# A conditioned hybrid decoder layer on 8 cores: modulation weights multiplied unsplit, attention in quadrants, paired weight transfers, and a rearranged second norm

## The edit

- A modulation chunk is multiplied as it arrives, in plain float32, with two matmuls of 32 stationary columns, each in one of four column groups of the array (`tile_position`). It gets no `whi` and no `wlo`. The rest of the stream is split as before.
- The weights lie in pairs in memory: one transfer brings two chunks (8 KB in a row for each partition), into a ring of 8 pairs. `whi` has 5 buffers, not 6.
- The order of the stream: 18 modulation units at the front, not 20, with the value and key chunks spread between them; three stand among the gates, one ahead of `w_o`, one behind it, and the last within and behind the last down unit.
- `xM` and its norm are gone; the own rows are copied from the normed window. Summing squares and scaling move from GpSimd to VectorE. The sample's key and value products move from TensorE to VectorE.
- Attention: tokens are put in four quadrants of 32 rows by position modulo 4, scores of a head take one bank of 512 columns, bias and mask are added by matmuls from small tables, and heads are scored in pairs.
- Second norm: scale and shift are applied behind the transpose, per channel, on VectorE and ScalarE; the transposes begin 9 chunks behind `w_o`, not 18. The convolution state of the FFN comes in one transfer, and its rows leave in one.
- At the end the last gate multiplies after the last modulation unit, and the rest of the output is computed ahead of it.

```diff
-RAW = 11
-HI = 6
+RAW = 16
+HI = 5
 
 ADA_COL = (0, 4, 1, 5, 2, 6, 3, 7, *range(8, 24))
-VA_BEFORE = (30, 38, 47, 54, 63, 70, 80, 87)
-K_BEFORE = (94, 101, 107, 113, 119, 125, 131, 137)
-KV0_BEFORE = (145, 147, 149, 151, 153, 155, 157, 159)
+VA_BEFORE = (28, 36, 44, 52, 60, 68, 76, 81)
+K_BEFORE = (85, 91, 97, 102, 107, 112, 117, 122)
+KV0_BEFORE = (128, 130, 132, 134, 136, 138, 140, 142)
+FRONT = 18
+AT_GATE = (0, 3, 6)
+TAIL_AT = (17, 19)
+DVE_SOFT, ACT_EXP, PE_TURN, ACT_PROB, PE_VAL, DVE_OUT, PE_O, ACT_O = 3, 5, 7, 9, 11, 14, 17, 19
+MOD_ACT = (1, 6)
+MOD_PE = (5, 10)
+MOD_DVE = (9, 14)
+MOD_GAIN = 7
...
         s += unit(kind, 0)
     for u in range(12):
+        if u in AT_GATE:
+            s += unit("ada", FRONT + AT_GATE.index(u))
         s += unit("gate", u)
     for u in range(4):
         s += unit("bra", u, 2) + unit("brb", u, 2) + unit("brc", u, 1)
-    s += unit("ada", 20)
+    s += unit("ada", 21)
     for u in range(4):
         s += unit("wo", u)
-    s += unit("ada", 21) + unit("ada", 22) + unit("ada", 23)
+    s += unit("ada", 22)
     for u in range(2 * FC):
         s += unit("up", u)
-    for u in range(4):
+    for u in range(3):
         s += unit("down", u, 2 * FC)
+    last = unit("ada", 23)
+    for q, chunk in enumerate(unit("down", 3, 2 * FC)):
+        if q in TAIL_AT:
+            s.append(last.pop(0))
+        s.append(chunk)
+    s += last
     return s
 
 
 STREAM = schedule()
...
+SPLIT, SPLITS_BY = [], []
+for _n, _chunk in enumerate(STREAM):
+    SPLITS_BY.append(len(SPLIT))
+    if _chunk[0] != "ada":
+        SPLIT.append(_n)
...
+    return chunks.reshape(NCH // 2, 2, P, CW).transpose(0, 2, 1, 3)
...
+    raw2 = [place(f"raw2_{i}", [P, 2, CW]) for i in range(RAW // 2)]
+    raw = [raw2[i // 2][:, i % 2, :] for i in range(RAW)]
...
-    H2_T = WO3 + 18
+    H2_T = WO3 + 9
...
-        def scores(h):
+        def scores(p):
 
             pe.wait_ge(qT_out, 2)
             pe.wait_ge(ks_out, 1)
             pe.wait_ge(ks_in, 16)
             pe.wait_ge(km_set, 1)
-            for bank in S:
+            pe.wait_ge(bias_in, 16 * 6)
+            both = [(S[e], e, 2 * p + e, slice(e * DH, (e + 1) * DH)) for e in range(2)]
+            add = lambda out, x, y: pe.matmul(out, x, y, start=False, stop=False, skip_group_check=True)
+            for bank, e, h, rows in both:
                 claim(bank, f"s{h}")
+                pe.matmul(bank.ap[:, 256:512], spread, tb12[:, h, :], start=True, stop=False, skip_group_check=True)
+                add(bank.ap, kmb[:, 512:512 + P], kmb[:, 0:512])
+            for c in range(4):
+                for bank, e, h, rows in both:
+                    add(bank.ap[32 * c:32 * c + 32, 0:256], spread[:, 32 * c:32 * c + 32], tb0[:, h, c:c + 256])
+            for bank, e, h, rows in both:
+                add(bank.ap[:, 0:S0], q_p[rows, p, :], kT0[rows, p, :])
+            for g in (1, 2):
+                for c in range(4):
+                    for bank, e, h, rows in both:
+                        add(bank.ap[32 * c:32 * c + 32, 128 + 128 * g:256 + 128 * g], q_p[rows, 2 * g + p, 32 * c:32 * c + 32],
+                            kT[rows, 2 * g + p - 2, 128 * (3 - c):128 * (4 - c)])
...
+                pe.wait_ge(raw_in[n % RAW // 2], 16 * (n // RAW + 1))
                 if n == 0:
-                    pe.wait_ge(c_lo, 1)
-                dst = MOD[u % 2].ap[0:4, :]
+                    pe.wait_ge(set_up, 2)
+                    keep_warm(WARM_FIRST)
+                    pe.wait_ge(c_set, 1)
+                if n < WARM_TO:
+                    keep_warm(WARM)
                 if q == 0:
-                    claim(MOD[u % 2], f"ada{u}")
+                    claim(MOD[u], f"ada{u}")
                 for i in range(2):
                     k = 2 * q + i
-                    pe.matmul(dst, cS[:, k, :], part(hi, i, 512), start=k == 0, stop=False)
-                    t = pe.matmul(dst, cS[:, k, :], part(lo, i, 512), start=False, stop=k == KD - 1)
-            elif kind == "k":
+                    group = slice(k % 4 * ML, (k % 4 + 1) * ML)
+                    t = pe.matmul(MOD[u].ap[group, :], cZ[:, k, :], part(raw[n % RAW], i, 512), start=k < 4, stop=k >= KD - 4,
+                                  tile_position=(0, k % 4 * ML))
+                t.then_inc(w_used, 1)
+                continue
+            m = SPLITS_BY[n]
+            pe.wait_ge(w_lo, m + 1)
+            hi, lo = whi[m % HI], wlo[n % RAW]
+            if kind == "k":
 
                 if q == 0:
-                    for bank in (*K_BANK[u], T):
+                    for bank in K_BANK[u]:
                         claim(bank, f"k{u}")
...
-                sp.wait_ge(w_used, n - RAW + 1)
-            sp.dma_start(raw[n % RAW], a["weights"][n]).then_inc(raw_in[n % RAW], 16)
+        for m in range(NCH // 2):
+            slot = m % (RAW // 2)
+            if 2 * m >= RAW:
+                sp.wait_ge(w_used, 2 * m - RAW + 2)
+            sp.dma_start(raw2[slot], a["weights"][m]).then_inc(raw_in[slot], 16)
 
         for j in range(4):
...
-        gp.dma_start(xM, a["xM"]).then_inc(xm_in, 16)
...
-        def normalize(i):
-
-            part = xW[:, 4 * i:4 * i + 4, :]
-            gp.tensor_tensor(part, part, rsb[:, 0:SEQ].unsqueeze(1).to_broadcast([P, 4, SEQ]), ALU.mult).then_inc(xw_norm, 1)
-
...
+        for dst, src, part in ((hMh, hWh, 0), (hMl, hWl, 1)):
+            gp.tensor_copy(dst[:, :, 0:TOK], src[:, :, TOK - 1::-1]).then_inc(hm_set, 1)
+            gp.tensor_copy(dst[:, :, TOK:SMP], src[:, :, 0:SMP - TOK]).then_inc(hm_set, 1)
+            gp.tensor_copy(dst[:, :, SMP:NR], hs[:, :, part:part + 1]).then_inc(hm_set, 1)
...
         gp.dma_start(kmask, a["kmask"]).then_inc(km_in, 16)
-        for h in range(HG):
-            for g0, n, w in ((0, 1, 256), (1, 2, 512)):
-                rows = bass.AP(d_bias.tensor, (h * G + g0) * BW, [[1, SMP], [BW, n], [1, w]])
-                dst = bias[0:SMP, h, SEG0[g0]:SEG0[g0] + n * w].rearrange("p (g n) -> p g n", n=w)
-                gp.dma_start(dst, rows).then_inc(bias_in, 16)
-                gp.dma_start(bias[SMP:NR, h, SEG0[g0]:SEG0[g0] + n * w].rearrange("p (g n) -> p g n", n=w),
-                             d_bias[h:h + 1, g0:g0 + n, RW:RW + w]).then_inc(bias_in, 16)
-        gp.dma_start(k_s[:, :, 0:NK], a["k_cache"]).then_inc(ks_in, 16)
+        gp.wait_ge(hm_set, 6)
+        rows_of = lambda at0, *pattern: bass.AP(d_bias.tensor, at0, [*pattern])
+        gp.dma_start(tb0[0:SLOTS, :, 0:NB0], rows_of(BT0, [4, SLOTS], [BW, HG], [1, NB0])).then_inc(bias_in, 16)
+        gp.dma_start(tb0[SLOTS:SLOTS + 1, :, 0:NB0], rows_of(BS0, [0, 1], [BW, HG], [1, NB0])).then_inc(bias_in, 16)
+        for g, (bt, bs) in enumerate(((BT1, BS1), (BT2, BS2))):
+            gp.dma_start(tb12[0:SLOTS, :, g * P:(g + 1) * P], rows_of(bt, [1, SLOTS], [BW, HG], [1, P])).then_inc(bias_in, 16)
...
-            gp.wait_ge(h2_pre, j + 1)
-            add(merged[:, cols], merged[:, cols], shift2[:, cols]).then_inc(h2_done, 1)
...
             if k % 4 == 0:
                 act.wait_ge(hs_pre, i + 1)
-                act.wait_ge(xw_norm, i + 1)
                 act.copy(hs[:, k:k + 4, 0], xs_h[:, k:k + 4]).then_inc(hs_hi, 1)
-            act.activation(xW[:, k, :], xW[:, k, :], ACT.Identity, bias=modc[:, k, 0:1], scale=coef[:, k, 0:1]).then_inc(h_pre, 1)
             act.wait_ge(h_pre, k + 1)
-            act.copy(hWh[:, k, :], xW[:, k, :]).then_inc(h_hi, 1)
-
-        def hm_high():
...
         def exp(h):
             act.wait_ge(s_soft, h + 1)
-            act.activation(sc, sc, ACT.Exp, bias=stats[:, 4 + h:5 + h], accum_out=stats[:, 8 + h:9 + h]).then_inc(s_exp, 1)
+            act.activation(sc[h % 2], S[h % 2].ap[0:AROWS, :], ACT.Exp, bias=a_stats[:, 4 + h:5 + h],
+                           accum_out=a_stats[:, 8 + h:9 + h]).then_inc(s_exp, 1)
+            act.wait_ge(s_exp, h + 1)
+            act.sem_inc(S[h % 2].free, 1)
...
+            if STREAM[n][0] != "ada":
+                m = SPLITS_BY[n]
+                act.wait_ge(raw_in[n % RAW // 2], 16 * (n // RAW + 1))
+                if m >= HI:
+                    act.wait_ge(w_used, SPLIT[m - HI] + 1)
...
+        def square_sums(i):
+            part = sqW[:, 4 * i:4 * i + 4, :]
+            dve.wait_ge(sq_done, 2 + i)
+            dve.tensor_tensor(part[:, 0:2, :], part[:, 0:2, :], part[:, 2:4, :], ALU.add).then_inc(sq_half, 1)
+            dve.wait_ge(sq_half, i + 1)
+            dve.tensor_tensor(part[:, 0, :], part[:, 0, :], part[:, 1, :], ALU.add).then_inc(sq_sum, 1)
...
-        def mod_low(u):
-            dve.wait_ge(mod_hi, u - 7)
-            if u == 8:
-                dve.wait_ge(sel_set, 1)
-            dve.tensor_tensor(mod_hl[ML:ML + 5, :], mod_sum[u % 2], mod_hl[0:5, :], ALU.subtract).then_inc(mod_lo, 1)
...
+        def gain_row(u):
+
+            first, gate, ready = (8, gate1, gain_in) if u < 12 else (20, gate2, gain3_in)
```

(143 more changed lines are left out.)

795 lines of the change are left out of this document (416 added, 379 removed).

## The program it belongs to

```python
mod = (jax.nn.silu(c) @ w_ada + b_ada).reshape(nb, N_MOD, 1, D_MODEL)      # D_MODEL 2048, N_MOD 6
h = rms_norm(x, norm_g[0]) * (1 + mod[:, 1]) + mod[:, 0]
q, k, v, p, gb, gc, hc, gl = jnp.split(h @ w_in, SPLITS, axis=-1)          # 12 heads of 64 in 3 groups
# dilated attention per group (windows 128/512/2048, dilation 1/4/16, 128 keys), relative bias:
s_ = jnp.where(valid, q @ k * ATTN_SCALE + bias, NEG_INF)
m = jnp.max(s_); p = jnp.exp(s_ - m); l = jnp.sum(p); o = (p / l) @ v      # groups weighted by softmax of m + log(l)
br_c = combine_groups(outs, lses).reshape(nb, t, ATTN_OUT) @ w_attn_br
br_a = (pooled(p) @ w_pool_grp * pool_scale) @ w_pool_br
br_b = (gb * causal_dwconv(gc * hc, conv_w)) @ w_conv_br
merged = gates[:, :, 0] * br_a + gates[:, :, 1] * br_b + gates[:, :, 2] * br_c
x = x + mod[:, 2] * rms_norm(merged @ w_o, norm_g[1])
h2 = rms_norm(x, norm_g[2]) * (1 + mod[:, 4]) + mod[:, 3]
uc = causal_dwconv(h2 @ w_up, ffn_conv_w)                                  # D_FF 5632
f = (jax.nn.gelu(uc[..., :D_FF], approximate=True) * uc[..., D_FF:]) @ w_down
x = x + mod[:, 5] * rms_norm(f, norm_g[3])
```

## The kernel as it stood

| what | before |
|---|---|
| time, median of 3 runs | 1236.41 us (1222.01 to 1238.22) |
| profiled execution: span of the slowest core | 1236.3 us (cores: 1216.2 to 1236.3) |
| TensorE busy | 1103.6 us, 89% |
| VectorE busy | 986.3 us, 80% |
| ScalarE busy | 841.0 us, 68% |
| GpSimd busy | 197.5 us, 16% |
| moved by DMA | 366.74 MB, mean 297 GB/s |

### Profiler output for the unedited kernel

The page is one execution under the profiler, slowest core; times in us unless marked ns, Lnnn a source line. Parts: engine busy times, 40 slices in busy tenths (PEclk is TensorE's granted clock), DMA queues, the critical chain, the costliest instruction groups (busy, mean ns, idle before and its releaser), DMA issues.

```text
span 1236.3 us, 13506 instructions; the slowest of 8 cores (1216.2 to 1236.3 us)
## 1 busy us (share of the span) xinstructions
PE 1103.6 (89%) x4638; PEld 670.5 (54%) x4638; DVE 986.3 (80%) x1034; ACT 841.0 (68%) x1011; POOL 197.5 (16%) x215
## 2 busy tenths in 40 slices
PE   3767899899999969999998799698989999999997
PEld 0233455355555636666675455256666666666554
DVE  3398857977678648787786998998999999988786
ACT  2647456755677647786675667778778778777664
POOL 2253200400000401520010210201111211110000
PEclk9989678789999999999999899799999999999999
DMA  9758668988999999999999999999999999999995
GB/s 283 253 173 265 214 202 272 301 254 279 282 297 342 299 293 325 305 331 287 305 290 331 303 299 324 311 325 321 330 329 325 331 330 325 326 329 333 328 331 182
DMA packets 103462, 366.74 MB, mean 297 GB/s; under 512 B 14925, under 2 KB 14953, under 8 KB 102456
## 3 DMA queue, kind: packets, MB, share of 16 engines
q1 hardware_dynamic: 97232, 352.91, 88.7%
q0 software_dynamic: 6160, 12.97, 3.9%
q10 hardware_dynamic: 2, 0.01, 0.0%
HBM read 364.59 MB, written 1.24 MB: 296 GB/s over the span
## 4 chain that ended last, share of the span: by engine, by line
PE 48%; DMA 24%; DVE 18%; ACT 5%; issue 3%; POOL 2%; SPq 0%; DVEq 0%; ACTq 0%
DMA raw<-in_weights 24%; DVE wlo L1488 12%; PE Y L392 9%; PE Y L394 8%; PE Y L393 8%; ACT whi L1178 3%; PE M L577 2%; PE M L578 2%; PE S L577 2%; PE S L578 2%; DVE t L1434 2%; DVE hWl L1271 1%; POOL sqW L691 1%; PE S L497 1%; PE S L392 1%
## 5 line engine op out<-in xcount | busy, mean ns | idle before, releaser
L1488 DVE TENSOR_TENSOR wlo<-raw,whi 128x1024 fp32r<-128x1024 f32 x672 | 838.5, 1284 | 215.5 <-ACT whi L1178 198.8
L1178 ACT CAST whi<-raw 128x1024 fp32r<-128x1024 f32 x672 | 690.8, 1049 | 335.3 <-DMA raw<-in_weights 203.5
L392 PE MATMUL Y<-whi,hMh 128*97 128x512 f32 x672 | 271.8, 404 | 37.4 <-DVE wlo L1488 37.2
L394 PE MATMUL Y<-wlo,hMh 128*97 128x512 f32 x672 | 266.5, 397 | 0.0
L393 PE MATMUL Y<-whi,hMl 128*97 128x512 f32 x672 | 265.9, 396 | 0.0
L392 PEld LDWEIGHTS Y<-whi,hMh 128*97 128x97 f32 x672 | 109.9, 164 | 100.8 <-DVE wlo L1488 58.0
L394 PEld LDWEIGHTS Y<-wlo,hMh 128*97 128x97 f32 x672 | 109.9, 164 | 46.7
L393 PEld LDWEIGHTS Y<-whi,hMl 128*97 128x97 f32 x672 | 110.0, 164 | 41.2
L577 PE MATMUL M<-whi,cS 128*4 128x512 f32 x192 | 88.0, 458 | 49.5 <-DVE wlo L1488 49.4
L577 PE MATMUL S<-whi,cS 128*4 128x512 f32 x192 | 83.2, 433 | 10.9 <-DVE wlo L1488 10.7
L578 PE MATMUL M<-wlo,cS 128*4 128x512 f32 x192 | 88.0, 458 | 0.0
(11 more groups left out here) (354 smaller groups left out, 1299.6 us busy)
## 6 DMA issues: line engine op xcount, KB each, us to landing
raw<-in_weights SPq DMA_DIRECT2D x672, 512.0 KB, 11.0
xW<-in_xW POOLq DMA_DIRECT2D x4, 1024.0 KB, 23.2
gate<-in_norm_g POOLq DMA_DIRECT2D x2, 776.0 KB, 11.9
bias<-d_bias POOLq DMA_DIRECT2D x4, 384.0 KB, 13.2
xM<-in_xM POOLq DMA_DIRECT2D x1, 776.0 KB, 13.1
scale<-in_norm_g POOLq DMA_DIRECT2D x1, 776.0 KB, 11.5
x<-in_xN POOLq DMA_DIRECT2D x1, 776.0 KB, 10.3
out_y<-mg SPq DMA_DIRECT2D x4, 128.0 KB, 2.3
```

The lines of the kernel that those rows point to most:

```text
L392: pe.matmul(dst, xh, hi, start=first, stop=False, skip_group_check=True)
L394: return pe.matmul(dst, xh, lo, start=False, stop=last, skip_group_check=True)
L1178: act.copy(whi[n % HI], raw[n % RAW]).then_inc(w_hi, 1)
L1488: dve.tensor_tensor(wlo[n % RAW], raw[n % RAW], whi[n % HI], ALU.subtract).then_inc(w_lo, 1)
```

## Timing with the edit

New time over old: 0.9003, so faster.

| what | before | after |
|---|---|---|
| time, median | 1236.41 us (1222.01 to 1240.24, 5 runs) | 1111.36 us (1109.93 to 1121.04, 5 runs) |
| ratio to before | | 0.9003, 95% interval 0.8926 to 0.908 |
| profiled execution: span of the slowest core | 1236.3 us | 1109.6 us (cores: 1089.8 to 1109.6) |
| TensorE busy | 1103.6 us | 997.2 us |
| VectorE busy | 986.3 us | 742.4 us |

The kernel is about 10% faster: 125 us by the medians. In some executions the cores of one die show a lower granted clock and need longer; the medians and ranges here are over all executions, while the ratios and their intervals leave those out. First the page of the kernel after, the span in 40 slices (27.7 us each).

The account below looks back on a forecast made before the run. The weight stream was taken as the bound from 340 us on, with the front held back by ScalarE and VectorE; gains of 55, 15, 8, about 15 and about 6 us, 99 together, take 1236 to about 1137 us, range 1105 to 1185.

Parts of the forecast that it names:

- The front: From 50 to 340 us, modulation chunks passing ScalarE and VectorE hold the stream at 244 GB/s; release gains 55 us, at most 75.
- The allowance for norms and sample products: In the front, 55 us were expected instead of up to 75, as norms and sample products still sit there.
- The ceiling of 329 GB/s: Whole stream recovers towards 329 GB/s; about 360 MB at that rate need 1094 us, so little under 1105 us is possible.
- attention and gates: Stretch of 300 us at 308 GB/s: gain of 15 us, at most 19, as the stream recovers towards 329 GB/s.
- merging and second norm: Stretch of 190 us at 313 GB/s: gain of 8 us, at most 9, as the stream recovers towards 329 GB/s.
- fewer small transfers: Fewer small transfers for bias, own rows and gains give about 15 us.
- The end: The shorter end of the kernel gives about 6 us.
- The strongest other way: Matmuls in different column groups don't overlap; the front's modulation chunks need 257 us of TensorE; kernel ends near 1275 us; 5%.

## Review

### Why the prediction came out right, and where its terms were off

**The cause.** The main cause of the 125 us is that the 192 modulation chunks no longer pass ScalarE and VectorE. With these two engines' work put back into the changed kernel, unused, it took 1198.71 us instead of 1111.36, 87.3 us more. Between the two profiled executions lie 89.1 us: 62.8 in the front, 18.0 between the first gate and the first up unit and 9.9 at the end (from the first query output to the first gate it was 2.3 less, in the up units 0.7 more). Nothing else that was tried comes near it: against the kernel before on the same chip, twice the matmuls for these chunks cost 24 us, single transfers 17 (13 by the times), and a ring of 11 instead of 16 another 9. These are costs in the changed kernel, where VectorE also has the sums of squares, the scaling and the sample's products; the kernel with split, single transfers and ring of 11 all put back lies 139 us above the changed one and 1.3% above the kernel before. The opposite, the split taken out of the kernel before and nothing else, wasn't run, so the 87 us are not a share of the 125.

**The front.** The prediction took the stretch up to 340 us as held back by the passage of the modulation chunks through ScalarE and VectorE, and gave its release 55 of at most 75 us. The mechanism was right. It measured about 71 us, the 96.6 us by which the first query output comes earlier, less about 25 for 16 chunks that were moved behind it. The allowance for norms and sample products was too large: VectorE was busy 113 of 290 us there, and the stream ran at 316 GB/s. A second term was missing from the sum: TensorE's work for a modulation chunk was about halved, from four matmuls, which start 0.23 us apart at full clock and so take some 0.9 us, to 0.50 us for the chunk. Doubled again, it made the first query output 15.5 us later on the slowest core and 25 to 31 us later on six others.

**The ceiling of 329 GB/s.** This is the step that failed. The prediction took 329 GB/s, the best stretch of before, as the most that the stream can reach, and so gave the up units no gain and called a time little under 1105 us the limit. They ran at 339 GB/s after and took 14.7 us less for the same chunks. With single transfers in the changed kernel they ran at 333 GB/s and took 5.3 us more, so paired transfers are one part of that rise. A ring of 11 changed nothing in it (331 and 332 GB/s). With the split, the single transfers and the ring of 11 all put back they still ran at 331 to 333 GB/s, so the other part lies in what was left of the change; the small transfers that no longer stand among the up units fit, and were not tried alone. The Trainium skill, "DMA: Bandwidth & Descriptors", section "Bandwidth", has a transfer's rate grow with its size and advises 1 MiB or more; that 1 MB transfers beat those of 512 KB by 339 to 333 GB/s here agrees with it in direction, at a gain of 2%.

**Attention to second norm.** Forecast were 15 us for attention and gates, 8 for merging and second norm, and 15 for fewer small transfers, 38 together; measured were about 13 us to the first gate and 21.8 from there to the first up unit, 35 together. The comparison is rough, as the saved bytes don't all lie in these stretches: of 5.4 MB, about 2.0 MB lie ahead of the first query output, some 6 us at 329 GB/s. The size was about right but its cause only partly: 18.0 us of the second stretch come back when the engines' splits are put back, and with the split, single transfers and ring of 11 all put back it took 316.1 us, where the kernel before took 310.9. So there the shortened second norm brought nothing by itself; in the changed kernel, the chunks beside it leave ScalarE and VectorE free.

**The end.** Forecast were 6 us. The end took 7.0 us longer, but with 8 modulation chunks moved into it, worth about 13 us at the stream's rate: about 6 gained.

**The strongest other way.** The prediction gave 5% to the case that matmuls in different column groups run one after the other and the kernel ends near 1275 us. The timeline shows four of them in 1.00 us, where one alone took 1.13 us at full clock from its start to its end, so it didn't happen. The 892 ns that the prediction took for one such matmul is the mean of one record, of which each matmul has two, at mixed clocks; what they would cost one after the other isn't shown by it, and the 1275 us rest on that misreading. A weaker form, TensorE at its low clock as the front's bound, was tried by doubling these matmuls: the first query output of the slowest core came only 15.5 us later, and the granted clock rose to 0.98 and 1.00 of full in the front. Part of it is true of the changed kernel all the same: its two cores with a clock of 0.80 in the front had TensorE busy for 142 of 150 us from 150 to 300 us (core 5) and their first query output at 324 and 325 us, the other six at 308 to 313.

**The sum.** 99 us were forecast and 125 measured, a time of 1111 us near the lower end of a range of 1105 to 1185. Two terms make the difference: the front, which gained about 71 us against 55 and some 6 for its share of the saved bytes, and the rate of the up units, left out with about 15. The others came to 41 us against some 38.

### What to carry to other kernels

Ask of each part of a stream what it must pass. An operand that meets only a few stationary columns can go to TensorE in plain float32, in column groups, and skip the split into high and low parts: here the split, put back, cost 87 us, though no engine was full with it (VectorE 184 and ScalarE 130 of 240 us in the front). Don't take the best rate in the old trace as a ceiling when the size and number of the transfers change too. And a chain that is shortened next to a loaded stream gains only if the engines that it uses get room; test it with the room taken away.

### What the runs showed of the hardware that was not expected

More work for TensorE raised its clock. From 60 to 300 us the granted clock of the changed kernel was 0.80 to 0.93 of full on the eight cores, with TensorE busy 214 to 221 of 240 us; the kernel with twice the modulation matmuls had 0.99 to 1.00 on all eight, busy 232 to 236 us. Over the whole span a core's mean clock was 0.97 to 0.99 in all four executions of the one with twice the matmuls, and 0.90 to 0.96 in all five of the changed kernel. Windows of the same core, first of the changed kernel:

```profile
60.00:300.00 240.00, 221.14 (x1038) 136.45 (x1039) 83.14 (x135) 49.45 (x75) 9.28 (x11) 0.80 0.96 313
```

and with the matmuls doubled (clock, DMA share and GB/s are the last three columns):

```profile
60.00:300.00 240.00, 234.51 (x1450) 137.21 (x1448) 81.66 (x137) 46.88 (x72) 9.19 (x11) 0.99 0.93 302
```

At the full clock of 2.4 GHz the second matmuls of the front's 144 chunks, about 72 us of added work at 0.50 us for a chunk, made the first query output 15.5 us later on the slowest core, which had run at 0.80, and 25 to 31 us later on the six that had run at 0.91 to 0.93. The part-way figures are means over time at 1.2 and at 2.4 GHz. That the clock rises with activity is what the Trainium skill says in "TensorE: Matmul & The Clock Gate", section "Part 1: The HAM clock gate (the "warmup" mystery)"; the runs agree.

The low clock struck a pair of cores in one stretch. In the kernel before, two of the eight cores had 0.80 and 0.82 from 60 to 300 us and moved 241 and 242 GB/s, the other six 0.91 to 0.95 and 254 to 262 GB/s; in the changed kernel it was 0.80 against 0.91 to 0.93, and 311 and 313 against 330 to 336 GB/s. Their first query output came some 9 to 19 us and 12 to 17 us later than that of the others, so that much of the slowest core's times goes with its clock; that the clock is the cause is inferred, from the busy TensorE of these cores.
